# Sample attention of a decoder step: the local branch moved between the samples

### What is the reference?

```python
def ab_sample(h, page_table, cache_cmp, cache_sel, win_buf, s_hgrn, w_in, w_out, lb, hnorm, pe, w1, w2):
    ...
    full_sel = jnp.concatenate([gather_pages(cache_sel, page_table).astype(kv_sel.dtype), kv_sel], axis=1)
    q_pos = PAST_LEN + jnp.arange(T)
    o_cmp, o_sel = nsa_cmp_sel(q, full_cmp, full_sel, q_pos, pe, w1, w2)
    kv_w = jnp.concatenate([win_buf.astype(kv_win.dtype), kv_win], axis=1)
    k_pos = PAST_LEN - w_buf + jnp.arange(w_buf + T)
    o_win = window_attn_dense(q, kv_w, q_pos, k_pos)
    out = merge_ab(o_a, o_cmp, o_sel, o_win, gates, w_out, h.dtype)
```

### Which lines change?

The sample attention becomes one queue of ten items: samples 0 and 1, the first half of the window, samples 2, 3 and 4, the second half, samples 5, 6 and 7. Every item goes through the same steps. The window rows have two buffers: those of the second half are read once the values of the first half are multiplied. Samples 4 and 5 swap the buffers they are gathered into, and the gather of sample 3 no longer waits for the window's values. The step `other_branches` moves from beside the third sample to beside the ninth item. The first weights of the output projection wait for the values of sample 4 and not of sample 5. The last transposes go to other PSUM banks.

```diff
-        wrow = [at(f"wrow{x}", R_G + 8192 * (x - 1) if x else R_W + 8192, [P, 2, 4, 256]) for x in range(4)]
+        wrow = [at("wrow0", R_W + 8192, [P, 2, 4, 256]), at("wrow1", R_G, [P, 2, 4, 256])]
         srows = [at(f"srows{x}", off, [P, 4, 1024]) for x, off in
                  enumerate((R_G + 49664, R_W + 16384, R_G + 33280, R_G + 8256))]
-        ktb = [at("ktb0", R_W, [P, 4, 512]), at("ktb1", R_G + 24832, [P, 4, 512])]
+        ktb = [at("ktb0", R_W, [P, 4, 512]), at("ktb1", R_G + 24832, [P, 4, 512]), at("ktb2", R_G, [P, 4, 512])]
...
+        ITEMS = ("s0", "s1", "w0", "s2", "s3", "s4", "w1", "s5", "s6", "s7")
+        LAST = len(ITEMS) - 1
+        BUFFER = (0, 1, 2, 3, 1, 0, 2, 3)
+
+        def place(item):
+            return ITEMS.index(item)
+
+        def selected(p):
+            return ITEMS[p][0] == "s"
+
+        def number(p):
+            return int(ITEMS[p][1])
+
+        def keys_tile(p):
+            return ktb[2 if p == 8 else p % 2]
...
-            order = ["K0_0", "K0_1", "wpt0", "K0_2", "wpt1", "K0_3", "wv0", "wv1", "S0"]
-            for b in range(1, NB):
-                order += [f"K{b}_{i}" for i in range(4)] + [f"PT{b - 1}", f"S{b}", f"V{b - 1}"]
-                order += ["base"] if b == 2 else []
-            return order + ["PT7", "ST", "V7"]
+            order = ["K0_0", "K0_1", "pre", "K0_2", "K0_3", "S0"]
+            for p in range(1, LAST + 1):
+                order += [f"K{p}_{i}" for i in range(4)] + [f"PT{p - 1}", f"S{p}"]
+                order += ["base"] if p == 8 else []
+                order += [f"V{p - 1}"]
+            return order + [f"PT{LAST}", "ST", f"V{LAST}"]
...
             window_rows(1)
+            new_rows(1)
+            sp.wait_ge(sP, PE_S[f"V{place('w0')}"])
             window_rows(2)
-            new_rows(1)
+            window_rows(3)
             new_rows(2)
-            sp.wait_ge(p_pv, len(SOFT))
-            window_rows(3)
             new_rows(3)
...
-            pool.wait_ge(sP, PE_S["wv1"])
             gather(pool, cache_sel[0], srows[3], 3, s_sr[3])
             for b in range(4, NB):
-                pool.wait_ge(sP, PE_S[f"V{b - 4}"])
-                gather(pool, cache_sel[0], srows[b % 4], b, s_sr[b % 4])
+                x = BUFFER[b]
+                pool.wait_ge(sP, PE_S[f"V{place(f's{x}')}"])
+                gather(pool, cache_sel[0], srows[x], b, s_sr[x])
...
+            def keys_back(p, i):
+                n = number(p)
+                if selected(p):
+                    x = BUFFER[n]
+                    if i == 0:
+                        pe.wait_ge(s_sr[x], 64 * (n // 4 + 1))
+                    source = [srows[x][:, i, 256 * e:256 * e + P] for e in range(4)]
+                else:
+                    b = 4 * n + i
+                    pe.wait_ge(s_wr[b // 2], 32)
+                    source = [wrow[(b // 2) % 2][:, b % 2, e, 0:P] for e in range(4)]
                 if i >= 2:
-                    pe.wait_ge(sA, ACT_S[f"k{b}_{i - 2}"])
-                else:
-                    pe.wait_ge(sA, ACT_S[f"k{b - 1}_{i + 2}" if b else f"wk{6 + i}"])
+                    pe.wait_ge(sA, ACT_S[f"k{p}_{i - 2}"])
+                elif p:
+                    pe.wait_ge(sA, ACT_S[f"k{p - 1}_{i + 2}"])
                 for e in range(4):
-                    last = pe.transpose(psum[:, 4 + i % 2, e * P:(e + 1) * P],
-                                        srows[b % 4][:, i, 256 * e:256 * e + P], ident[:, :])
+                    last = pe.transpose(psum[:, 4 + i % 2, e * P:(e + 1) * P], source[e], ident[:, :])
                 done(last)
...
-            window_keys(0)
-            window_keys(1)
-            spread()
-            window_keys(2)
-            window_keys(3)
-            window_scores(0)
-            for b in range(4, NB):
-                window_keys(b)
-            window_scores(1)
             keys_back(0, 0)
             keys_back(0, 1)
-            window_probs_back(0)
+            spread()
             keys_back(0, 2)
-            window_probs_back(1)
             keys_back(0, 3)
-            window_values(0)
-            window_values(1)
-            selected_scores(0)
-            for b in range(1, NB):
+            scores(0)
+            for p in range(1, LAST + 1):
                 for i in range(4):
-                    keys_back(b, i)
-                probs_back(b - 1)
-                selected_scores(b)
-                selected_values(b - 1)
-                if b == 2:
+                    keys_back(p, i)
+                probs_back(p - 1)
+                scores(p)
+                if p == 8:
                     other_branches()
-            probs_back(7)
+                values(p - 1)
+            probs_back(LAST)
...
-            for b in range(6):
-                window_keys(b)
-            window_exponential(0)
-            window_keys(6)
-            window_keys(7)
-            keys(0, 0)
-            keys(0, 1)
-            window_exponential(1)
-            keys(0, 2)
-            keys(0, 3)
-            for b in range(1, NB):
-                keys(b, 0)
-                keys(b, 1)
-                exponential(b - 1)
-                keys(b, 2)
-                keys(b, 3)
-            exponential(7)
+            def keys(p, i):
+                act.wait_ge(sP, PE_S[f"K{p}_{i}"])
+                if i == 0 and p >= 2:
+                    act.wait_ge(sP, PE_S[f"V{place('w1')}" if p == 8 else f"S{p - 2}"])
+                act.activation(keys_tile(p)[:, i, :], psum[:, 4 + i % 2, :], ACT.Copy).then_inc(sA, 1)
+
+            def exponential(p):
+                act.wait_ge(sD, DVE_S[f"mx{p}"])
+                n = number(p)
+                if selected(p):
+                    act.activation(sc[:, p % 2, :], sc[:, p % 2, :], ACT.Exp, bias=st[:, 0, n:n + 1],
+                                   accum_out=st[:, 1, n:n + 1]).then_inc(sA, 1)
+                else:
+                    act.wait_ge(sP, PE_S[f"PT{p - 2}"])
+                    act.activation(sc[:, p % 2, :], psum[:, p % 2, :], ACT.Exp, bias=wst[:, n, 0:1],
+                                   accum_out=wst[:, n, 1:2]).then_inc(sA, 1)
+
+            for p in range(LAST + 1):
+                keys(p, 0)
+                keys(p, 1)
+                if p:
+                    exponential(p - 1)
+                keys(p, 2)
+                keys(p, 3)
+            exponential(LAST)
...
             masked_scores(0)
-            for b in range(1, NB):
-                probs(b - 1)
-                masked_scores(b)
-                if b == 5:
-                    dve.wait_ge(sP, PE_S["V3"])
+            for p in range(1, LAST + 1):
+                probs(p - 1)
+                if p == 8:
+                    dve.wait_ge(sP, PE_S[f"V{place('w1')}"])
+                    step(dve.tensor_copy(owin[:, :, :].rearrange("p x d -> p (x d)"), psum[:, 7, 0:2 * P]))
+                masked_scores(p)
+                if p == 6:
+                    dve.wait_ge(sP, PE_S[f"V{place('s3')}"])
                     step(dve.tensor_copy(osel[:, 0, :], psum[:, 6, 0:P]))
-            dve.wait_ge(sA, ACT_S["ex7"])
+                if p == 7:
+                    dve.wait_ge(sA, ACT_S[f"ex{place('w1')}"])
+                    chained(dve.reciprocal(wst[:, :, 2], wst[:, :, 1]))
+                    chained(dve.tensor_tensor(wst[:, :, 3], wst[:, :, 2], mg[:, 16:18], ALU.mult))
+                    step(dve.tensor_tensor(wwin[:, :, :], e32w[:, :].unsqueeze(1).to_broadcast([P, 2, 32]),
+                                           wst[:, :, 3].unsqueeze(2).to_broadcast([P, 2, 32]), ALU.mult))
...
-            sp.wait_ge(sP, PE_S["V5"])
+            sp.wait_ge(sP, PE_S[f"V{place('s4')}"])
```

More of the change, by code:

```diff
@@ L2136, in act_selected @@
+            return order + [f"PT{LAST}", "ST", f"V{LAST}"]
         def act_selected():
-            order = ["k0_0", "k0_1", "wx1", "k0_2", "k0_3"]
-            for b in range(1, NB):
-                order += [f"k{b}_0", f"k{b}_1", f"ex{b - 1}", f"k{b}_2", f"k{b}_3"]
-            return order + ["ex7"]
+            order = [f"k0_{i}" for i in range(4)]
+            for p in range(1, LAST + 1):
+                order += [f"k{p}_0", f"k{p}_1", f"ex{p - 1}", f"k{p}_2", f"k{p}_3"]
+            return order + [f"ex{LAST}"]
@@ L2153, in build @@
-        DVE_S = steps("gg", "pgz", "masks", "qe", "cmpmax", "pcs", "pgsel", "cmpw", "knz", "pre", "wm0", "wm1",
-                      "ptw0", "ptw1", "ww", "ow", *dve_selected(),
-                      "rowd", "osel1", "wrow", "wsel", "pnT", "osb", "lo")
+            for p in range(1, LAST + 1):
+                order += [f"pts{p - 1}"]
+                order += ["ow"] if p == 8 else []
+                order += [f"ma{p}", f"mx{p}"] if selected(p) else [f"mx{p}"]
+                order += ["osel0"] if p == 6 else ["ww"] if p == 7 else []
@@ L2156, in build @@
+            return order + ["st", f"pts{LAST}"]
+        PE_S = steps(*pe_selected(), "wc", "out", "shift")
```

(185 more changed lines are left out.)

15 lines of the change are left out of this document (removed).

### What does the profiler show before the change?

How to read it: one execution, slowest core, us unless ns; L and a number is a source line. 1 busy time by engine, 2 the same in 40 slices (tenths; PEclk the granted TensorE clock), 3 DMA queues, 4 the chain that set the end, 5 groups by cost and what they waited for, 6 DMA issues and landing times.

```text
span 2923.4 us, 49276 instructions
## 1 busy us (share of the span) xinstructions
PE 2813.5 (96%) x21195; PEld 2679.2 (92%) x21195; DVE 1194.3 (41%) x1244; ACT 625.7 (21%) x1092; POOL 1009.4 (35%) x484
## 2 busy tenths in 40 slices
PE   7999999999898799999999999999999999999998
PEld 7999878886776599999999999999999999999998
DVE  6121274345443315444334444416335434444345
ACT  4100045556564302001110011311111110001102
POOL 6342100000001444444444444533554444444340
PEclk9999999989998899999999999999999999999999
DMA  5112242300103531111111111311211111111111
GB/s 182 45 46 61 92 133 84 104 13 2 74 2 119 185 109 44 44 51 43 44 49 45 48 43 50 123 37 51 89 43 51 44 49 44 44 50 43 50 50 58
DMA packets 204235, 185.46 MB, mean 63 GB/s; under 512 B 8013, under 2 KB 185426, under 8 KB 202362
## 3 DMA queue, kind: packets, MB, share of 16 engines
q1 hardware_dynamic: 193290, 160.28, 17.5%
q0 software_dynamic: 4608, 16.78, 1.6%
q10 hardware_dynamic: 6192, 6.29, 0.8%
HBM read 162.41 MB, written 25.09 MB: 64 GB/s over the span
## 4 chain that ended last, share of the span: by engine, by line
PE 79%; issue 8%; DVE 6%; ACT 2%; POOL 2%; DMA 2%; SPq 0%; another core or an unknown queue 0%; POOLq 0%; DVEq 0%; ACTq 0%
PE psum L266 50%; PE psum L476 6%; PE psum L298 5%; PE psum L1484 4%; PE psum L1890 2%; PE psum L286 2%; PE psum L1864 2%; DVE xlo L338 2%; POOL whl L237 1%; PE psum L1827 1%; PE psum L1468 1%; POOL whl L240 1%; DVE nmax L1993 1%; DMA wrow<-in_state_win_kv 1%; PE psum L313 1%
## 5 line engine op out<-in xcount | busy, mean ns | idle before, releaser
L266 PE MATMUL psum<-xhi,whl 128*128 128x344 f32 x4704 | 874.7, 321 | 1.7 <-ACT vCs L692 0.6
L237 POOL TENSOR_TENSOR whl<-wraw,zeroc 128x1024 fp32r<-128x1024 f32 x186 | 373.2, 2006 | 1154.6 <-PE psum L266 824.7
L266 PEld LDWEIGHTS psum<-xhi,whl 128*128 128x128 f32 x4704 | 765.7, 188 | 2.6 <-issue 1.7
L240 POOL TENSOR_TENSOR whl<-wraw,whl 128x1024 fp32r<-128x1024 f32 x186 | 501.7, 2697 | 14.6
L266 PE MATMUL psum<-xlo,whl 128*128 128x344 f32 x2352 | 500.0, 321 | 0.0
L266 PE MATMUL psum<-ahi,whl 128*128 128x344 f32 x2304 | 427.4, 319 | 0.2
L266 PEld LDWEIGHTS psum<-xlo,whl 128*128 128x128 f32 x2352 | 398.8, 189 | 0.0
L266 PEld LDWEIGHTS psum<-ahi,whl 128*128 128x128 f32 x2304 | 373.0, 188 | 4.4 <-DVE ftmp L558 3.8
L545 DVE CAST ahi<-frel 128x1032 fp32r<-128x1032 f32 x64 | 171.2, 2675 | 475.5 <-ACT frel L522 475.1
L520 ACT ACTIVATE frel<-psum 128x1032 f32<-128x1032 f32 x64 | 66.2, 1034 | 1232.9 <-PE psum L266 1189.9
L558 DVE TENSOR_TENSOR ftmp<-psum,fscale 128x1032 f32<-128x1032 f32 x127 | 156.4, 1231 | 307.6 <-PE psum L266 247.2
(11 more groups left out here) (431 smaller groups left out, 3048.9 us busy)
## 6 DMA issues: line engine op xcount, KB each, us to landing
wraw<-in_w_ffn SPq DMA_DIRECT2D x128, 512.0 KB, 3.8
rows<-in_cache_cmp_kv SPq DMA_DIRECT2D x128, 128.0 KB, 2.5
wraw<-in_w_in_ab SPq DMA_DIRECT2D x26, 512.0 KB, 3.8
hT<-h_spill SPq DMA_DIRECT2D x8, 1032.0 KB, 9.3
wraw<-in_w_in_c SPq DMA_DIRECT2D x16, 512.0 KB, 3.8
h_spill<-hT SPq DMA_DIRECT2D x4, 1032.0 KB, 7.9
h_spill<-hT SPq DMA_DIRECT2D x1, 4128.0 KB, 13.1
wrow<-in_state_win_kv SPq DMA_DIRECT2D x4, 1024.0 KB
```

What stands on the lines that cost most here:

```text
L237: pool.tensor_tensor(whl[:, s, 0, :], raw, zeroc[:, 0:1].to_broadcast([P, UNIT]), ALU.add).then_inc(w_hi, 1)
L240: pool.tensor_tensor(whl[:, s, 1, :], raw, whl[:, s, 0, :].bitcast(F32), ALU.subtract).then_inc(w_ready, 1)
L266: last = pe.matmul(psum[:, 3 * bset + c, 0:TC], w, rhs[ah][:, k0 + k, c * TC:(c + 1) * TC], start=(k == 0 and n == 0), stop=(k == kn - 1 a ...
```

### How long did it take before?

| what | value |
|---|---|
| time, median of 3 runs | 2920.98 us (2914.64 to 2922.89) |
| the profiled execution's own time | 2925.13 us |
| span of the profiled execution | 2923.4 us, mean granted TensorE clock 0.982 |
| TensorE matmul busy | 2813.5 us (96%) |
| GpSimd busy | 1009.4 us (35%) |
| VectorE / ScalarE busy | 1194.3 us (41%) / 625.7 us (21%) |
| first transposes of the sample stage | 940.16 us |
| first matmul of the output projection | 1023.17 us |

### What was predicted before the run?

TensorE was taken to set the pace nearly everywhere, but window rows at the start of the sample stage. The sum 6.8 - 3 - 3 + 1, about 2 us less, gave 2919 us, between 2910 and 2927.

### Did it help?

The kernel needs nearly the same time, 0.31% more.

The changed kernel took 2927.86 us (median of 14 runs, 2915.67 to 2930.47), the kernel before 2919.11 us (median of 14 runs, 2910.61 to 2922.89). The ratio is 1.0031, with a 95% interval of 1.0022 to 1.0040: about 9 us slower, which is clear of the noise. The span of the profiled execution is 2926.2 us.

A forecast was written before the change was run, and what follows sets the result against it.

The forecast's parts named there:

- the wait for the second half's window rows: Sample stage: the second half's 2 MB, read beside gathers, land after 11 to 17 us plus 1.89; TensorE waits 3 us (1 to 7).
- The start on sample 0 and 5.6 us for each item: Sample stage: first scores at 947.2, nine more items at 5.6 us, 3 us of other branches; last scores at 1000.6, 6.8 us gained.
- 3 us for a slow clock in one item at the start: Start of the sample stage: the clock is low there, and one item on it costs 3 us more.
- A shorter tail, by 1 us, behind the last scores: Behind the last scores: the steps stay; weights that are split earlier leave it 1 us shorter at best.
- The strongest way to a slower kernel: Second half's rows take the full 17 us and more, TensorE idles 7 us, two items run slowly: about 2928 us; slower chance 0.08.
- A reading beside the sum: Start of the sample stage, kernel before: third and fourth window buffers are late, first sample's scores come only at 965.40.

### Why was the prediction wrong?

The changed kernel took 2927.86 us, 9 us over the kernel before (ratio 1.0031, 1.0022 to 1.0040). The prediction was 2919 us, a gain of about 2 us that would not show, with a range of 2910 to 2927. The term that failed is the wait for the second half's window rows, put at 3 us: TensorE stood idle for 15.3 us.

**The main cause.** With two buffers for the window's rows instead of four, the rows of the second half are read only when the first half's values are done, at 960.2 us, beside the gathers of samples 4 to 7. The read of 2 MB took 25.6 us, and TensorE stood idle for 15.3 us before the seventh item. With that read left out, and everything else of the change kept, the kernel took 2909.5 us, 18.5 us less than the changed kernel (2928.0 on the same chip) and 7.5 less than the kernel before (2917.0 there), which does read those 2 MB.

**Where the read's time went.** While it ran, its queue moved 2084 packets of 1.0 KB and the gathers' queue 1981 packets of 3.6 KB in the mean. With the later gathers held back until the read had landed, it took 10.2 us and the kernel 2915.8 us. With the same rows read in pieces of 4 KB its share of the bytes rose from 23% to 42% (to 51% where both queues had work throughout), it took 13.9 us and the kernel 2916.9 us. So the loss is neither the lateness alone nor small pieces alone, but small pieces beside large ones in another queue: either remedy brought the kernel back to the time before.

The trace of the kernel before already had this rate. The view of its DMA queues from 930 to 935 us, where the pair of window buffers that took 17.03 us begins, and from 936 to 944 us:

```profile
q1 hardware_dynamic: 1239, 1.25, 80.6%
q0 software_dynamic: 22, 0.09, 4.5%
...
q0 software_dynamic: 681, 2.47, 78.1%
q1 hardware_dynamic: 680, 0.70, 24.9%
```

In the first stretch 1.25 MB of the pair's 2.1 moved with next to no gather packets beside them. In the second both queues had work, with equal counts, and the window rows got 22% of the bytes. So more than half of the pair's bytes had moved before the gathers came. An estimate from the second stretch alone, 0.70 MB in 8 us, gives 24 us for 2.1 MB; the read in the changed kernel took 25.6.

Point by point:

- *The start on sample 0 and 5.6 us for each item.* Right. The first scores came 6.2 us after the stage's start and the items every 5.4 us. With the second half's read left out the last scores come 59.1 us after the start of the stage, against 66.4 to 67.2 in the kernel before. I had 60.4 against 67.2.
- *3 us for a slow clock in one item at the start.* Too much. In the kernel before, the granted clock stood at 0.50 from 940 to 960 us, while TensorE twice waited for window rows; in the changed kernel, whose TensorE had no such wait, it was 1.00 from 945 us. The second scores came 4.5 us after the first, so the term was 0 in both traces of the changed kernel. It was 1.6 us with the read left out and with the rows in pieces of 4 KB (the first scores were still slow, and the second came 6.1 us after them). A slow clock returned elsewhere: behind the idle time the clock was at 0.50, and the 16 transposes of the seventh item took 3.9 us, against 2.5 us at full clock. That is the 1.3 us between the idle time of 15.3 us and the item's loss of 16.6.
- *3 us of wait for the second half's rows, 1 to 7.* This is the step that failed, by its size: 15.3 us. The wait and its cause were right, the price of the read was not. I reckoned with 11 to 17 us for the pair of window buffers, the 17 from a pair beside two gathers, and with rows wanted 12 us after they are asked for. But two gathers are 4 MB, and here a pair ran beside the end of one gather and three more, 7.2 MB, and took 25.6 us and 1.7 more for the new rows, while TensorE wanted the first of it after 10. More than half of the pair behind the 17 us had moved before the gathers came, and I did not ask how long gathers would keep coming this time. They took 77% of the bytes while the read ran.
- *A shorter tail, by 1 us, behind the last scores.* 15.4 to 15.8 us before and 13.3 to 13.7 after, so about 2.
- *The strongest way to a slower kernel: the full 17 us and more, 7 us of idle time, a slow clock behind it, 2928 us.* It is what happened in kind, but that 2928 us was hit is luck: the idle time was 8 us longer than in that case, and the clock cost 1.3 us in place of one slow item at the start and two behind the wait, some 9 us, so that two errors cancel. Slower by over 0.3% had a chance of 0.08 and stood outside the range.
- *A reading beside the sum.* I called the third and fourth window buffers late in the kernel before. Its trace has TensorE waiting for the second (1.05 us) and the fourth (3.08 us). No term of the sum hangs on it.

With 15.3 in place of 3 and 0 in place of 3 for the clock, the sum reads 6.8 - 15.3 - 1.3 + 2, a loss of 8 us. The measured loss is 9, of which the traces of the stage show 4 to 7; where the rest comes from stays open.

### What carries over to other kernels?

When a buffer is given up, the read that it held moves to a point where other reads run. Count the bytes that all queues will ask for from that point until the data is wanted, and not only the bytes of the read. A transfer's time in the trace before is a price only if the same neighbours ran beside all of it; cut it into stretches, by the packets of each queue, before you use it. Then look at the size of the pieces: here a queue with pieces of 1 KB beside one with pieces of mostly 4 KB got 22 to 23% of the bytes, and its data landed only when the gathers were nearly through, though it was wanted first. The same rows read in long pieces, or a gather that waits until the urgent read has landed, gave back 11 to 12 us here.

### What did the runs show of the hardware?

- Two DMA queues that both had work moved nearly the same number of packets, whatever their size: 1534 against 1520 in 18 us and 681 against 680 in 8 us (the kernel before) with packets of 3.6 and 1.0 KB, and 380 against 381 in 7 us with packets of 3.7 and 3.9 KB. The DMA engines moved 391 to 406 GB/s meanwhile in the first case.
- Pieces of 1 KB were not slow where next to nothing ran beside them: the last buffer of 1 MB in the kernel before took 5.2 to 5.5 us from issue to landing, and the pair moved 1.25 MB in 5 us.
- A copy of 2 KB took 1.7 us with little beside it and 4.75 us beside gathers. In the changed kernel the copy issued at 976.6 us, when the first buffer of the pair had landed, released TensorE only at 986.2, 9.6 us later. It had been issued behind the pair's second buffer, on the same queue, and that buffer landed at 986.6.
- TensorE's granted clock was 0.50 (1.2 GHz) for 20 us of the stage in the kernel before, in which TensorE twice waited for rows, and again behind the idle time of 15.3 us in the changed kernel. In the changed kernel, whose TensorE did not wait in the first items, it was 1.00 (2.4 GHz) from 945 us on.
